# One low part per expert job made by GpSimd instead of VectorE, in a two-layer hybrid model with a mixture of experts

## The chip, the cores and the metric

The kernel runs on one core of a Trainium2 chip. The metric is the device time of one execution in microseconds (us); 2% decides the verdict faster, same or slower, and the chances of the prediction go by 0.2%. Engine names in the profile: PE is TensorE (matmul), DVE is VectorE, ACT is ScalarE, POOL is GpSimd, SP is SyncE, which here issues the loads of the weights.

## The reference, cut to what matters

256 tokens of width 1024 go through two layers. Each layer has a mixer of four parts (a recurrent one, a dilated attention, a latent attention and a gated linear recurrence), and then a feed-forward part: dense in the first layer, eight experts in the second. The change touches only the experts:

```python
def moe_swiglu(h, w_router, w1, w3, w2):
    logits = (h @ w_router).astype(jnp.float32)
    top_v, top_i = lax.top_k(logits, TOP_K)            # 2 of 8 experts
    gates = jax.nn.softmax(top_v, axis=-1)
    combine = jnp.sum(jax.nn.one_hot(top_i, N_EXPERTS, dtype=jnp.float32) * gates[..., None], axis=-2)
    out = jnp.zeros_like(h)
    for e in range(N_EXPERTS):
        out = out + combine[..., e:e + 1].astype(h.dtype) * swiglu(h, w1[e], w3[e], w2[e])
    return out
```

`swiglu(h, w1, w3, w2)` is `(silu(h @ w1) * (h @ w3)) @ w2`, with an expert width of 3584. Everything is float32.

## The kernel before, in words

**Float32 from three matmuls.** Each float32 operand is split in a high part, which TensorE takes at full speed, and a low part, the rest. A product is then high times high, high times low and low times high. So each piece of weights needs two passes after it has landed: ScalarE writes the high part `wh` (`split_high`, L448 to L454), and VectorE writes the low part `wl` as the weights minus `wh` (`split_low`, L456 to L459). Both are tiles of 128 x 2048, in four buffers.

**Jobs and stages.** The experts run as jobs of up to 128 tokens; this input makes eight jobs. A job has 14 pairs of chunks of the expert's width, numbered 0 to 13, and each pair has three stages of 1 MB of weights: two up stages (w1 and w3, one for each half of the 1024 inputs) and one down stage (w2). The matmuls of the up stages are L383, those of the down stages L408, 12 per stage. Between them a pair is gated: ScalarE takes the silu (L480), VectorE multiplies it with the other half (L522, `gate`), PE turns the result (L396), ScalarE makes its high part `gh` (L493) and VectorE its low part `gl` (L531). In one step PE does up stage 0 of a pair, the turn of the pair ahead, up stage 1, and the down stage of the pair ahead.

**The order around a boundary.** The engines are programmed apart, each with its own order written out by hand, and wait for each other through semaphores. `w_high` and `w_split` count the high and the low parts made; `stage_used` the stages that PE has done; `gated` and `g_split` the gates and their low parts. Between two jobs the orders are:

- VectorE (L937 to L949): the low part of the first up stage of the next job (`up(0, 0)`, L940), then `dve_end_a` with `gl` of pair 12, the low part of the last down stage and the gate of pair 13, then `gl` of pair 13, the low parts of the next job's gathered rows (L905), and the low parts of the next stages.
- ScalarE (L825 to L836): the same order with the high parts.
- PE (L773 to L782): up stage 1 of pair 13, the down stage of pair 12, the turn of pair 13, the gather of the next job's rows (8 transposes of `xrow`), the last down stage, and the up stages of the next job. The last down stage waits until `w_split` counts both the low part of the next job's first stage and its own (`pe_down`, L401).
- GpSimd (L991 to L994): the load of the next job's rows (L982), and the store of the finished job's rows (L986), which waits until ScalarE has copied them.

**The ring.** The weights land in seven slots. SP issues the loads in order, each as soon as the low part of the stage that had the slot seven stages before is counted in `w_split` (`stages`, L1025 to L1034).

After the last job GpSimd scales and adds the rows of the other jobs (L1007, L1008) while VectorE makes the low parts of the last job.

Of the kernel before, what the change touches and what calls it, by code (L numbers as in the profile page):

```python
# [21 lines left out]
F32 = mybir.dt.float32  # L22
# [4 lines left out]
ALU = mybir.AluOpType  # L27
# [40 lines left out]
SLOTS = 7  # L68
# [78 lines left out]
def program(nc, A, out):  # L147
    ctx = ExitStack()
    with ctx:
# [10 lines left out]
        def sem(name):  # L160
            if name not in sems:
                sems[name] = ctx.enter_context(nc.semaphore(name))
            return sems[name]
# [76 lines left out]
        wh = sb("wh", [P, 4, 8 * T], F32R)  # L240
        wl = sb("wl", [P, 4, 8 * T], F32R)
# [63 lines left out]
        def flat_slot(slot):  # L305
            return slot_of(slot).rearrange("p k t -> p (k t)")
# [16 lines left out]
        class Run:  # L323
# [7 lines left out]
            def up(self, m, part):  # L331
                if isinstance(m, int) and m == 0:
                    if self.follows and part == 0:
                        return self.stages - 1, 3
                    return self.stages + part, part
                return self.stages + 3 * m - 1 + part, (2, 0)[part]
# [111 lines left out]
        def split_high(act, run, i, buf, used=None):  # L448

            stage = run.stages + i  # L450
            wait(act, "stage_used", stage - 2 if used is None else used)
            slot, n = run.place(i)
            act.wait_ge(sem(f"w_ready{slot}"), n)
            nc.scalar.activation(wh[:, buf], flat_slot(slot), ACT.Copy).then_inc(sem("w_high"), 1)  # L454

        def split_low(dve, run, i, buf, used=None):  # L456
            dve.wait_ge(sem("w_high"), run.stages + i + 1)
# [398 lines left out]
        def dve_moe(dve, settle, tt_, ts, stt, recip):  # L856
# [80 lines left out]
            with dve.Fori(1, n_jobs) as j:  # L937
                run, nxt = job(j - 1), job(j, True)
                up, down = splitter(dve, split_low, nxt)
                up(0, 0)  # L940
                dve_end_a(dve, run, True)
                dve_gated_low(dve, run, last)
                gathered(j)
                up(0, 1)
                up(1, 0)
                up(1, 1)
                dve_gate(dve, nxt, 0, 0)
                down(0)
                dve_steps(dve, nxt)  # L949
            j = last_job(dve)  # L950
            run = job(j)
# [19 lines left out]
        def pool_moe(pool, settle):  # L971
            pool.wait_ge(sem("zero_filled"), 16)
            pool.wait_ge(sem("h_copied"), 4)
            pool.wait_ge(sem("slots_ready"), 1)
            for tt in range(TT):
                for i in range(2):
                    pool.indirect_dma_start(job_x, bass.IndirectOffsetOnAxis(ap=sidx[:, 2 * tt + i:2 * tt + i + 1], axis=0),
                                            hrows()[:, tt], None).then_inc(sem("rows_placed"), 16)
            pool.wait_ge(sem("rows_placed"), 32 * TT)

            def load(j):
                pool.dma_start(xrow[:], job_x[bass.ds(j * C, C), :]).then_inc(sem("x_loaded"), 16)  # L982

            def store(j):
                pool.wait_ge(sem("acc_copied"), 2 * j + 2)
                pool.dma_start(job_y[bass.ds(j * C, C), :], yj[:]).then_inc(sem("y_stored"), 16)  # L986

            pool.dma_start(fin, A["final_norm"].rearrange("(a d) -> a d", a=1).broadcast_to([P, D])
                           ).then_inc(sem("fin_in"), 16)
            n_jobs = jobs_of(pool)  # L990
            with pool.Fori(1, n_jobs) as j:  # L991
                pool.wait_ge(sem("gathered"), 2 * j)
                load(j)
                store(j - 1)  # L994
            j = last_job(pool)
            pool.wait_ge(sem("y_stored"), 16 * j + 16)
            settle(nc.gpsimd.tensor_tensor(ssq[:], R("gate", 0, TT), R("gate", 0, TT), ALU.mult))
            for tt in range(TT):
                for i in range(2):
                    pool.indirect_dma_start(yrow(tt, i), None, job_y,  # L1000
                                            bass.IndirectOffsetOnAxis(ap=sidx[:, 2 * tt + i:2 * tt + i + 1], axis=0)
                                            ).then_inc(sem("y_rows"), 16)
            pool.wait_ge(sem("y_rows"), 32 * TT)
            for tt in range(TT):
                for i in range(2):
                    y = yrow(tt, i)
                    settle(nc.gpsimd.tensor_scalar(y, y, choice("gate")[:, i, tt:tt + 1], None, ALU.mult))  # L1007
                    settle(nc.gpsimd.tensor_tensor(xtok()[:, tt], xtok()[:, tt], y, ALU.add), "rows_summed")  # L1008


        @block.sync
        def _(sp):
            def load(slot, dst, src):
                sp.dma_start(dst, src).then_inc(sem(f"w_ready{slot}"), 16)

            def mixer_unit(layer, u):
                slot = u % RING_M
                if u < NU - 1:
                    load(slot, flat_slot(slot), A["w_in"][layer, u])
                elif u == NU - 1:  # L1020
                    load(slot, flat_slot(slot)[:, 0:KT * UNITS[u][1]], A["w_in_end"][layer])
                else:
                    load(slot, flat_slot(slot), A["w_out"][layer, u - NU])

            def stages(run, w, row, at, after_mixer=0):  # L1025
                for i in at:
                    slot, _ = run.place(i)
                    if after_mixer and i < SLOTS:

                        last = last_unit(slot) if slot < RING_M else NU  # L1030
                        sp.wait_ge(sem("out_used"), 2 * NO * (after_mixer - 1) + NO + last - NU + 1)
                    else:
                        sp.wait_ge(sem("w_split"), run.stages + i - SLOTS + 1)
                    load(slot, flat_slot(slot), w[bass.ds(row + i * P, P), :])  # L1034

            sp.dma_start(const[:, 0:NFIRST], A["const"][:, 0:NFIRST]).then_inc(sem("first_in"), 16)
            for b in range(4):
                sp.dma_start(proj[:, 0:KT].rearrange("p (a b) t -> p a (b t)", a=TT)[:, :, b * T:(b + 1) * T],
                             A["x"][0].rearrange("(a p) d -> p a d", p=P)[:, :, b * T:(b + 1) * T]
                             ).then_inc(sem(f"x_in{b}"), 16)  # L1040
            for layer in range(DEPTH):
                for u in range(LU):
                    slot = u % RING_M
                    if u >= RING_M:

                        sp.wait_ge(sem("unit_used"), layer * NU + u - RING_M + 1)
                    elif layer:

                        sp.wait_ge(sem("w_split"), dense.last_split(slot))
                    mixer_unit(layer, u)  # L1050
                    if layer == 0 and u == 1:
                        sp.dma_start(const[:, NFIRST:NCONST], A["const"][:, NFIRST:NCONST]).then_inc(sem("const_in"), 16)
                if layer == 0:
                    stages(dense, A["ffn_w"], 0, range(3 * PAIRS_D), 1)


            def expert(i):
                return sp.value_load(jt[0:1, bass.ds(i, 1)], min_val=0, max_val=NE - 1) * (3 * PAIRS_E * P)

            end = 3 * PAIRS_E - 1  # L1060
            stages(job(0), A["moe_w"], 0, range(end), 2)
            n_jobs = jobs_of(sp)
            with sp.Fori(1, n_jobs) as j:
                row, prev = expert(j), expert(j - 1)
                run = job(j)
                slot, _ = run.place(-1)
                sp.wait_ge(sem("w_split"), run.stages - SLOTS)
                load(slot, flat_slot(slot), A["moe_w"][bass.ds(row, P), :])
                slot, _ = run.place(0)
                sp.wait_ge(sem("w_split"), run.stages - SLOTS + 1)  # L1070
                load(slot, flat_slot(slot), A["moe_w"][bass.ds(prev + end * P, P), :])
                stages(run, A["moe_w"], row, range(1, end))
            j = last_job(sp)
            stages(job(j), A["moe_w"], expert(j), (end,))

            for tt in range(TT):
                sp.wait_ge(sem("out_ready"), tt + 1)
                sp.dma_start(out[0][tt * P:(tt + 1) * P, :], hrows()[:, tt]).then_inc(sem("out_stored"), 16)
            sp.wait_ge(sem("out_stored"), 16 * TT)
# [1089 lines left out]
```

## Time and profile before

| | us |
|---|---|
| median of 3 runs | 1719.46 (1718.02 to 1720.07) |
| profiled execution | 1719.11 |
| its span in the trace | 1717.5 |
| PE busy | 1593.9 (93%) |
| VectorE busy | 1322.9 (77%) |
| ScalarE busy | 1047.4 (61%) |
| GpSimd busy | 147.9 (9%) |
| `wl` of L458, 369 on VectorE | 853.5, 2.318 each |
| `wh` of L454, 369 on ScalarE | 705.6, 1.914 each |

Busy shares are means over the whole span; the expert jobs are its right half. The chain that ended last has PE for 79% of the span and VectorE for 11%. A matmul's recorded 0.39 us holds its way through the array; in a dense stretch the next one starts 0.23 us later.

### The profile page before, as it was taken

To read this page: it belongs to the slowest core of one execution; us is meant where nothing else is said; L and a number is where in the kernel's file an instruction comes from. 1 tells how busy PE (TensorE), PEld (TensorE's weight loads), DVE (VectorE), ACT (ScalarE), POOL (GpSimd) and SP (SyncE) were. 2 spreads that over 40 slices of the span, in tenths; PEclk is the share of its full clock that TensorE was granted. 3 is DMA by queue.
4 is the path that set the end of the run, shared out by engine and by line. 5 is a ranking of instruction groups with operands and counts; after the bars stand their busy time and mean duration, and the time that the engine had idled before them with its cause. 6 is when DMAs were issued, how large, how long until landed. Compare 5 with 4: busy or idle time off the path is not lost.

```text
span 1717.5 us, 25728 instructions
## 1 busy us (share of the span) xinstructions
PE 1593.9 (93%) x9284; PEld 1370.3 (80%) x9284; DVE 1322.9 (77%) x1204; ACT 1047.4 (61%) x1033; POOL 147.9 (9%) x154
## 2 busy tenths in 40 slices
PE   6978978999797897799999999999999999999997
PEld 5877868999796786778788788788788787887776
DVE  4888655444457875678888888888888888888997
ACT  4534344343445344467777777777777777777775
POOL 1152100000003320000000000000000000000720
PEclk8989998999999999799999999999999999999999
DMA  6429135553242200679999899999999999999993
GB/s 236 160 78 386 46 136 204 177 185 131 74 147 89 75 1 1 280 283 374 360 384 375 352 395 374 362 383 375 367 377 375 376 370 376 375 373 350 402 357 122
DMA packets 67974, 456.88 MB, mean 266 GB/s; under 512 B 7264, under 2 KB 8448, under 8 KB 16464
## 3 DMA queue, kind: packets, MB, share of 16 engines
q1 hardware_dynamic: 59696, 425.28, 64.3%
q0 software_dynamic: 8080, 30.84, 4.7%
q8 instruction: 33, 0.54, 0.1%
q14 instruction: 21, 0.17, 0.0%
q10 hardware_dynamic: 144, 0.05, 0.0%
HBM read 432.54 MB, written 23.59 MB: 266 GB/s over the span
## 4 chain that ended last, share of the span: by engine, by line
PE 79%; DVE 11%; ACT 4%; issue 4%; DMA 0%; DVEq 0%; SPq 0%; ACTq 0%
PE bank L383 32%; PE bank L408 17%; PE bank L386 8%; PE bank L1171 8%; PE bank L636 6%; PE bank L412 4%; DVE wl L458 2%; PE bank L396 1%; PE bank L668 1%; ACT wh L454 1%; DVE ml L623 1%; DVE hs L1915 1%; PE bank L1176 1%; DVE rw L1817 1%; ACT mh L617 1%
## 5 line engine op out<-in xcount | busy, mean ns | idle before, releaser
L458 DVE TENSOR_TENSOR wl<-ring,wh 128x2048 fp32r<-128x2048 f32 x369 | 853.5, 2318 | 180.4 <-ACT wh L454 177.6
L454 ACT ACTIVATE wh<-ring 128x2048 fp32r<-128x2048 f32 x369 | 705.6, 1914 | 120.0 <-PE bank L408 48.3
L383 PE MATMUL bank<-wh,xh 128*128 128x512 f32 x896 | 359.7, 401 | 4.6 <-DVE wl L458 3.1
L383 PE MATMUL bank<-wh,xl 128*128 128x512 f32 x896 | 350.6, 391 | 0.0
L383 PE MATMUL bank<-wl,xh 128*128 128x512 f32 x896 | 349.1, 390 | 0.0
L383 PEld LDWEIGHTS bank<-wh,xh 128*128 128x128 f32 x896 | 168.4, 188 | 37.5 <-DVE wl L458 3.8
L383 PEld LDWEIGHTS bank<-wh,xl 128*128 128x128 f32 x896 | 168.1, 188 | 37.1
L383 PEld LDWEIGHTS bank<-wl,xh 128*128 128x128 f32 x896 | 168.7, 188 | 32.5
L408 PE MATMUL bank<-wh,gh 128*128 128x512 f32 x448 | 176.7, 394 | 13.6 <-DVE gl L531 12.6
L408 PE MATMUL bank<-wh,gl 128*128 128x512 f32 x448 | 175.1, 391 | 0.0
L408 PE MATMUL bank<-wl,gh 128*128 128x512 f32 x448 | 175.1, 391 | 0.0
L480 ACT ACTIVATE silu<-bank,const 128x256 f32<-128x256 f32 x134 | 62.3, 473 | 113.2 <-PE bank L383 72.2
L636 PE MATMUL bank<-xh,mh 128*128 128x256 f32 x336 | 101.3, 302 | 32.2 <-DVE xl L587 17.5
L493 ACT ACTIVATE gh<-bank 128x256 fp32r<-128x256 f32 x112 | 42.9, 383 | 123.0 <-PE bank L396 123.0
L617 ACT ACTIVATE mh<-ring 128x1024 fp32r<-128x1024 f32 (+1 forms) x52 | 52.8, 1024 | 101.3 <-PE bank L636 101.1
L408 PEld LDWEIGHTS bank<-wh,gh 128*128 128x128 f32 x448 | 84.4, 188 | 36.3 <-DVE gl L531 16.5
L386 PE MATMUL bank<-xh,wh 128*128 128x256 f32 x352 | 101.0, 287 | 5.3 <-DVE xl L587 5.3
L623 DVE TENSOR_TENSOR ml<-ring,mh 128x1024 fp32r<-128x1024 f32 (+1 forms) x52 | 61.7, 1200 | 55.7 <-ACT mh L617 55.0
L386 PE MATMUL bank<-xh,wl 128*128 128x256 f32 x352 | 100.8, 286 | 0.0
L386 PE MATMUL bank<-xl,wh 128*128 128x256 f32 x352 | 100.8, 286 | 0.0
L408 PEld LDWEIGHTS bank<-wh,gl 128*128 128x128 f32 x448 | 84.5, 189 | 17.8
L636 PE MATMUL bank<-xh,ml 128*128 128x256 f32 x336 | 98.6, 294 | 0.0
(321 smaller groups left out, 2476.0 us busy)
## 6 DMA issues: line engine op xcount, KB each, us to landing
ring<-in_moe_w SPq DMA_DIRECT2D x336, 1024.0 KB, 5.0
ring<-in_ffn_w SPq DMA_DIRECT2D x33, 1024.0 KB, 4.8
ring<-in_w_in SPq DMA_DIRECT2D x24, 1024.0 KB, 4.9
ring<-in_w_out SPq DMA_DIRECT2D x8, 1024.0 KB, 4.9
job_x<-xrow POOLq DMA_DIRECT2D x1, 8192.0 KB, 27.8
job_y<-xrow POOLq DMA_DIRECT2D x1, 8192.0 KB, 46.4
xrow<-job_x POOLq DMA_DIRECT2D x7, 512.0 KB, 9.8
job_y<-yj POOLq DMA_DIRECT2D x7, 512.0 KB, 5.8
```

Source lines behind the costliest of these rows:

```text
L383: ins = nc.tensor.matmul(up_bank(run, par, 0)[:], x[:, 0:C], w[b][:, k], **kw)
L386: ins = nc.tensor.matmul(up_bank(run, par, item)[:, kind * T:(kind + 1) * T], w[b][:, k, at:at + P], x, **kw)
L408: ins = nc.tensor.matmul(bank[2 + o][:], g[:, a, 0:C], w[b][:, a, o * 512:(o + 1) * 512], start=first and a == 0 and g is gh and b == 0, s ...
L412: ins = nc.tensor.matmul(bank[2 + o // 2][:, o % 2 * T:(o % 2 + 1) * T], w[b][:, a, o * P:(o + 1) * P], g[:, a], start=False, stop=False, ...
L454: nc.scalar.activation(wh[:, buf], flat_slot(slot), ACT.Copy).then_inc(sem("w_high"), 1)
L458: nc.vector.tensor_tensor(wl[:, buf], flat_slot(run.place(i)[0]), wh[:, buf].bitcast(F32), ALU.subtract).then_inc(sem("w_split"), 1)
L480: nc.scalar.activation(silu[:, item], up_bank(run, par, item)[:, 0:T], ACT.Silu, bias=cst("zero")).then_inc(sem("silu_done"), 1)
L493: nc.scalar.activation(o, i, ACT.Copy).then_inc(sem("g_high"), 1)
L617: nc.scalar.activation(mh[:, part, :, 0:n], unit_weights(u)[:, 4 * part:4 * part + 4, 0:n], ACT.Copy).then_inc(sem("unit_high"), 1)
L623: nc.vector.tensor_tensor(ml[:, part, :, 0:n], unit_weights(u)[:, 4 * part:4 * part + 4, 0:n], mh[:, part, :, 0:n].bitcast(F32), ALU.subtr ...
L636: ins = nc.tensor.matmul(o[:, c * T:(c + 1) * T], l, r, start=part == c == k == n == 0, stop=part == 1 and k == 3 and n == 2, skip_group_c ...
L1171: ins = nc.tensor.matmul(o, l, r, start=start, stop=stop)
```

## The change

GpSimd makes the low part of the first up stage of each job but the first. VectorE no longer makes it, and before it makes the next low part it waits until that one is counted. GpSimd does it between its load and its store, when the high part is there and all the low parts ahead of it are counted. As GpSimd's low part and VectorE's of the last down stage can now come in either order, SP waits for both before it refills the slot of the first stage.

```diff
+        def split_low_pool(pool, run, i, buf, used=None):
+            pool.wait_ge(sem("w_high"), run.stages + i + 1)
+            pool.wait_ge(sem("w_split"), run.stages + i)
+            nc.gpsimd.tensor_tensor(wl[:, buf], flat_slot(run.place(i)[0]), wh[:, buf].bitcast(F32), ALU.subtract
+                                    ).then_inc(sem("w_split"), 1)
+
         def split_low(dve, run, i, buf, used=None):
...
                 run, nxt = job(j - 1), job(j, True)
                 up, down = splitter(dve, split_low, nxt)
-                up(0, 0)
                 dve_end_a(dve, run, True)
                 dve_gated_low(dve, run, last)
                 gathered(j)
+                dve.wait_ge(sem("w_split"), nxt.stages + 1)
                 up(0, 1)
...
                 pool.wait_ge(sem("gathered"), 2 * j)
                 load(j)
+                splitter(pool, split_low_pool, job(j, True))[0](0, 0)
                 store(j - 1)
...
-            def stages(run, w, row, at, after_mixer=0):
+            def stages(run, w, row, at, after_mixer=0, paired=None):
...
-                        sp.wait_ge(sem("w_split"), run.stages + i - SLOTS + 1)
+                        sp.wait_ge(sem("w_split"), run.stages + i - SLOTS + 1 + (i == paired))
...
-                stages(run, A["moe_w"], row, range(1, end))
+                stages(run, A["moe_w"], row, range(1, end), paired=SLOTS - 1)
```

## Rows read from the trace of the kernel before

**Rows 1.** The page: TensorE's granted clock, tenths of full speed, 40 slices.

```profile
PEclk8989998999999999799999999999999999999999
```

**Rows 2.** Waits of the DMA queue, 720 to 1690 us: total us, times, longest us.

```profile
SPq L1014 <- DVE wl L458: 768.6, 319, 22.4
```

**Rows 3.** Chain of waits, 720 to 1690 us: start us, us, what.

```profile
970.49 3.02 PE bank L408 x12
...
1574.17 3.02 PE bank L408 x12
```

**Rows 4.** Timeline of PE around a boundary: start us, us, engine, line, operation, count, idle before.

```profile
957.74 0.38 PE L396 MATMUL bank<-const,gate 128*128 128x128 f32 x2
...
966.17 0.38 PE L396 MATMUL bank<-const,gate 128*128 128x128 f32 x2
...
968.93 0.39 PE L383 MATMUL bank<-wh,xl 128*128 128x512 f32 x1
970.49 0.50 PE L408 MATMUL bank<-wh,gh 128*128 128x512 f32 x1 [1.17 <-DVE gl L531]
...
973.34 0.38 PE L396 MATMUL bank<-const,gate 128*128 128x128 f32 x2
...
974.73 0.50 PE L408 MATMUL bank<-wh,gh 128*128 128x512 f32 x1
```

**Rows 5.** Timeline of VectorE at the same boundary.

```profile
967.81 2.29 DVE L458 TENSOR_TENSOR wl<-ring,wh 128x2048 fp32r<-128x2048 f32 x1
970.01 0.42 DVE L531 TENSOR_TENSOR gl<-bank,gh 128x256 fp32r<-128x256 f32 x1
970.35 2.28 DVE L458 TENSOR_TENSOR wl<-ring,wh 128x2048 fp32r<-128x2048 f32 x1
972.54 0.42 DVE L522 TENSOR_TENSOR gate<-bank,silu 128x256 f32<-128x256 f32 x1
974.25 0.42 DVE L531 TENSOR_TENSOR gl<-bank,gh 128x256 fp32r<-128x256 f32 x1 [1.29 <-ACT gh L493]
```

**Rows 6.** Timeline of ScalarE at the same boundary.

```profile
967.27 0.36 ACT L493 ACTIVATE gh<-bank 128x256 fp32r<-128x256 f32 x1
967.53 1.91 ACT L454 ACTIVATE wh<-ring 128x2048 fp32r<-128x2048 f32 x1
```

**Rows 7.** Timeline of GpSimd in the last job.

```profile
1624.23 6.89 POOL L1007 TENSOR_SCALAR wide<-wide,rt 128x1024 f32<-128x1024 f32 x1
1631.20 2.60 POOL L1008 TENSOR_TENSOR hT<-hT,wide 128x1024 f32<-128x1024 f32 x1
```

**Rows 8.** Timeline of VectorE in the last job, beside rows 7.

```profile
1628.74 2.79 DVE L458 TENSOR_TENSOR wl<-ring,wh 128x2048 fp32r<-128x2048 f32 x1
1631.45 0.41 DVE L522 TENSOR_TENSOR gate<-bank,silu 128x256 f32<-128x256 f32 x1
1631.79 4.16 DVE L458 TENSOR_TENSOR wl<-ring,wh 128x2048 fp32r<-128x2048 f32 x1
```

**Rows 9.** Timeline of GpSimd in the first mixer.

```profile
149.43 1.09 POOL L1164 TENSOR_TENSOR mtm<-rw,const 128x512 f32<-128x512 f32 x1 [7.78 <-PE bank L1171]
```

**Rows 10.** Stretches: us, busy us (count) of each engine, granted clock, DMA share, GB/s.

```profile
221.00:230.00 9.00, 6.37 (x54) 5.97 (x53) 6.60 (x7) 7.09 (x14) 0.00 (x0) 1.00 0.00 1
681.60:688.40 6.80, 4.77 (x21) 4.37 (x22) 3.06 (x4) 0.86 (x2) 0.00 (x0) 0.50 0.01 2
746.40:749.80 3.40, 3.40 (x10) 2.65 (x9) 3.40 (x3) 0.00 (x0) 0.00 (x0) 0.50 0.39 106
```

**Rows 11.** Timeline of PE: work that followed an idle time, with that time.

```profile
225.72 0.55 PE L1176 MATMUL bank<-const,ssb 128*128 128x128 f32 x3 [2.63 <-ACT ssb L1583]
...
682.22 1.11 PE L1176 MATMUL bank<-const,pin 128*128 128x128 f32 x4 [3.45 <-DVE pin L1811]
...
745.48 0.47 PE L408 MATMUL bank<-wh,gh 128*128 128x512 f32 x1 [2.37 <-DVE gl L531]
```

**Rows 12.** The page, DMA issues: count, KB each, us from issue to landing.

```profile
ring<-in_moe_w SPq DMA_DIRECT2D x336, 1024.0 KB, 5.0
```

## The prediction

> **What bounds the kernel now.** First the page's slices: TensorE's granted clock is at its full level through the right half, the expert jobs [rows 1]. Then the waits of the DMA queue there: it waits for VectorE's `wl` 319 times [rows 2], that is, loads wait for free slots, the weights come early and TensorE sets the pace. Then the chain of waits, which in the expert jobs is PE work almost without a break: the matmuls behind the break of each boundary between jobs come at 970.49 and, five boundaries on, at 1574.17, 120.74 us apart with the same 3.02 us [rows 3]. So I work out one boundary, 960 to 978 us, and take it seven times. Last the timeline of that boundary on each engine. In the steady part two matmul steps start 8.43 us apart (957.74 and 966.17) and leave no gap [rows 4]. At the boundary they leave one. The last matmul of the last up stage starts at 968.93, the next would follow 0.23 us later, at 969.16, and starts at 970.49 [rows 4]. It waited for `gl` of chunk pair 12, which VectorE ran at 970.01, straight behind a `wl` at 967.81 [rows 5]. That `wl` is the low part that the change moves: the first stage of the next job, needed only by the matmuls behind the last down stage's. Below, D12 and D13 are the down stages of pairs 12 and 13; D13 is the last.
>
> Behind it the chain through VectorE is: low part of D13 at 970.35, gate at 972.54, then on PE the turn of the gate at 973.34, ScalarE's `gh`, `gl` at 974.25, and D13's matmuls at 974.73 [rows 4, 5].
>
> **The change, part by part.**
>
> *VectorE loses the moved low part.* That is 2.29 us at each of 7 boundaries [rows 5]. ScalarE's `gh` of pair 12 ends at 967.63 (967.27 + 0.36) [rows 6], the low part ahead ends at about 967.9, so `gl` runs 967.9 to 968.3. D12's matmuls then start at 969.16, and the 1.33 us before them (970.49 - 969.16) are gone. They end at about 971.9 (12 at 0.23 us). What is late next is the gate of pair 13: behind D13's low part, whose high part ScalarE makes at 967.53 for 1.91 us, to 969.44 [rows 6]. Without any disturbance VectorE runs D13's low part 969.5 to 971.75 and the gate to 972.1; the turn follows at 972.15, and D13's matmuls 1.39 us behind the turn, as now (974.73 - 973.34), at 973.5. That would be 1.2 us per boundary.
>
> *GpSimd gains a 128x2048 subtraction.* It waits for the high part of the first stage and for the low part of D12, so it starts at about 968.0 (0.1 us from signal to start, an estimate; `gl` ending at 974.67 lets PE start at 974.73 [rows 4, 5]). The trace has no such size on this engine. At 128x512 one takes 1.09 us [rows 9]. At 128x1024 one issued at 1631.20 ends at 1633.80 [rows 7], but VectorE's `wl` of 1628.74 + 2.79 ran until 1631.53 [rows 8], so its own time is 2.27 us. The step from 512 to 1024 is 1.18 us; two more such steps give 2.27 + 2.36 = 4.6 us. Ends: 4.4 us, four times the 1.09, and 5.2 us, twice the 2.60 us with its wait. I take 4.6 us, so it ends at 972.6. The Trainium skill, "GPSIMD Engine Reference", section "Elementwise — side-by-side cycle accounting", gives 4497 ns for a two-input fp32 operation of 2048 elements; by it the end would come 0.1 us sooner and the sum would be 0.7 us smaller.
>
> *VectorE and GpSimd meet.* This decides. D13's low part (both inputs in SBUF) becomes ready at 969.5, in the middle of GpSimd's 968.0 to 972.6. The nearest row is the same VectorE instruction in the last job: issued at 1631.79, while GpSimd's tensor_tensor of 1631.20 to 1633.80 runs, it takes 4.16 us instead of 2.29 and ends at 1635.95, 2.15 us after GpSimd [rows 7, 8]. It did nothing in between. The gate at 1631.45, with one input in PSUM, takes 0.41 us under the same GpSimd work [rows 8], so `gate` and `gl` aren't held up. I take full exclusion: D13's low part ends at 972.6 + 2.15 = 974.8, the gate (it starts 0.08 us before that end, as now, and takes 0.42) at 975.1, the turn at 975.2, D13's matmuls at 975.2 + 1.39 = 976.6. Now they start at 974.73. So a boundary gets 1.85 us longer, and seven 13.0 us. The ends of GpSimd's time give 1.65 and 2.45 us per boundary, 11.6 and 17 us. Below, with no exclusion at all, stands the gain of 1.2 us of rival 2.
>
> The Trainium skill, "SBUF — State Buffer", section "Who interferes with whom", says that of two such instructions the one issued first keeps the shared port and the other blocks fully. The tensor_tensor row above agrees, and by the rule the sum is the same 13.0 us. A tensor_scalar of GpSimd, issued at 1624.23, took 6.89 us [rows 7]: there the one issued first seems to have lost, against the rule.
>
> *The clock.* TensorE now stands idle from about 972.1 (end of D12's last matmul) to 975.2, 3.1 us, once per boundary. Between 225 and 746 us the trace has eight idle times of 2.3 to 3.5 us that began at the full clock, the first of 2.63 us, the last of 2.37 us [rows 11]. Around the first the clock stays at 1.00; behind the 3.45 us ahead of 682.22 it is 0.50 for 6.8 us, and behind the last 0.50 for 3.4 us [rows 10, 11], which is the lower level of 1.2 GHz. In all, six of the eight were followed by it. In dense work, the last of them, it cost half of its 3.4 us, 1.7 us. The ends are 0 and 7 x 1.7 = 12 us. I take 5 of 7 boundaries: 8.5 us, less a little, since the first part of it can fall on the short wait before D13's matmuls: 8 us.
>
> *The queues.* GpSimd's store of the job's rows comes behind the subtraction, but waits for copies after D13 anyway, and its load of the next rows is issued ahead of it. The slot of the first stage is freed when both low parts are done, 974.8 instead of 970.1, 4.7 us later; SP's later loads queue behind that one. Cover: a slot is refilled 7 stages ahead, 7 x 8.43 / 3 = 19.7 us, of which the landing takes 5.0 us [rows 12], the high part 1.9 and the low part 2.3: some 10 us are left, so I cost it at nothing. VectorE's added wait stands behind its lows of the gathered rows, at about 977, when the count has long been reached: nothing. With the cover gone each would cost at most the 4.7 us.
>
> *Sum.* 13.0 + 8 = 21 us. TensorE runs without a gap in the job between, so nothing is won back. From the profiled execution's own 1719.1 us (1717.5 of span): 1740. It lies 0.35 us under the median of the three runs, which is nothing here.
>
> **Rivals.**
>
> 1. *Exclusion, but the clock holds.* For it: the 2.63 us of idle without a drop [rows 10, 11]. Against it: the 2.37 us with one. Time: 1719.1 + 13.0 = 1732.
>
> 2. *Faster: the two engines don't exclude each other here.* If D13's low part runs in its 2.3 us beside GpSimd, D13's matmuls start at 973.5, 1.2 us earlier, at 7 boundaries: 1719.1 - 8.4 = 1710.7. It holds as long as GpSimd ends before 973.5, that is, takes less than 5.5 us. Against it: the 4.16 us row. For it: that row is of another pair of tiles.
>
> 3. *No change: GpSimd yields.* If VectorE gets the port at 969.5 and GpSimd goes on at 971.75, it ends at 974.9, and D13's matmuls, which wait for both low parts, start at 974.95: 0.2 us late, 1719.1 + 1.5 = 1720.6. For it: GpSimd's tensor_scalar issued at 1624.23, with one tensor to read, took 6.89 us beside VectorE's lows [rows 7], so it was kept waiting. Against it: the tensor_tensor, which kept its place.
>
> 4. *GpSimd is much slower,* 6 us or more with this output type, which no row shows on it: at least 3.2 us per boundary and a low clock at all seven: 1719.1 + 22 + 12 = 1753.
>
> **How the numbers follow.** Forecast (exclusion, and a low clock after most boundaries) 0.62, 1740 with its own range of 1734 to 1748; rival 1 0.19; rival 2 0.09; rival 3 0.06; rival 4 0.04. A measurement tells 0.2%, 3.4 us, from no change. Rival 2 is faster; rival 3 the same; the rest slower, 0.85. The range of 1724 to 1748 leaves out rivals 2 to 4 for the most part, 0.19.
>
> **What would show it.** In the profile after: 7 subtractions on GpSimd of 4 to 5 us, starting with VectorE's `gl` of pair 12; D12's matmuls without a gap before them; D13's low part of about 5.3 us (from 969.5 to 974.8 here) instead of 2.3; 3 us of idle ahead of the turn; a granted clock of 0.5 for some 3.4 us behind most boundaries; 123.5 us or so from one boundary to the next instead of 120.7. I am wrong if D13's low part keeps its 2.3 us, or if PE does not wait at the turn.

## The result: 1.5% slower, 1743.15 us against 1718.74

The kernel after takes 1743.15 us (median of 4 runs, 1741.98 to 1744.21); the kernel before took 1718.74 us beside it. The ratio is 1.0146, 95% interval [1.0134, 1.0158]: 24 us lost. That is under the 2% of the verdict, so it counts as the same, but it is clear of the noise. The profiled execution has a span of 1740.3 us where that of before had 1717.5.

The page of the kernel after, first the granted clock by slices (as in [rows 1]), then the groups of the two subtractions: count | busy us, mean ns | idle before, releaser.

```profile
PEclk9999988999899998899999999999999999999999
...
L464 DVE TENSOR_TENSOR wl<-ring,wh 128x2048 fp32r<-128x2048 f32 x362 | 858.2, 2374 | 196.3 <-ACT wh L454 192.9
...
L459 POOL TENSOR_TENSOR wl<-ring,wh 128x2048 fp32r<-128x2048 f32 x7 | 32.6, 4659 | 747.9 <-DVE wl L464 747.9
```

VectorE has seven low parts fewer (362 for 369), and yet its `wl` is busy for 858.2 us instead of 853.5. GpSimd's seven take 4.66 us each. The waits of the expert jobs, 720 to 1712 us, hold a line that the kernel before did not have there (total us, times, longest us):

```profile
PE bank L396 <- DVE gate L528: 22.5, 7, 3.2
```

TensorE now waits seven times, 3.2 us each, at the turn of the gate of pair 13. The same boundary as in [rows 4 to 6], on the clock of this execution. VectorE first:

```profile
969.11 0.41 DVE L537 TENSOR_TENSOR gl<-bank,gh 128x256 fp32r<-128x256 f32 x1
970.77 5.31 DVE L464 TENSOR_TENSOR wl<-ring,wh 128x2048 fp32r<-128x2048 f32 x1 [1.25 <-ACT wh L454]
976.00 0.41 DVE L528 TENSOR_TENSOR gate<-bank,silu 128x256 f32<-128x256 f32 x1
977.77 0.42 DVE L537 TENSOR_TENSOR gl<-bank,gh 128x256 fp32r<-128x256 f32 x1 [1.35 <-ACT gh L499]
```

GpSimd:

```profile
969.28 4.65 POOL L459 TENSOR_TENSOR wl<-ring,wh 128x2048 fp32r<-128x2048 f32 x1 [105.78 <-DVE wl L464]
```

PE:

```profile
970.23 0.39 PE L383 MATMUL bank<-wh,xl 128*128 128x512 f32 x1
970.46 0.39 PE L408 MATMUL bank<-wh,gh 128*128 128x512 f32 x1
...
976.55 0.69 PE L396 MATMUL bank<-const,gate 128*128 128x128 f32 x2 [3.21 <-DVE gate L528]
977.03 1.92 PE L1183 MATMUL bank<-const,xrow 128*128 128x128 f32 x8
978.60 0.78 PE L408 MATMUL bank<-wh,gh 128*128 128x512 f32 x1
```

The stall that the change aimed at is gone: D12's matmuls follow the last up stage in 0.23 us (970.23 to 970.46). Then GpSimd's subtraction runs from 969.28 to 973.93. D13's low part is issued in its middle, at 970.77, takes 5.31 us instead of 2.28, and ends at 976.08, 2.15 us after GpSimd. Gate, turn and D13's matmuls come behind it. The eight transposes of the gather took 1.04 us before; here they take 1.92, in a stretch with a granted clock of 0.50. The row of before:

```profile
973.56 1.04 PE L1176 MATMUL bank<-const,xrow 128*128 128x128 f32 x8
```

Stretches of the kernel after (columns as in [rows 10]): behind the four boundaries with 3.4 us of low clock, and behind the three with 6.8.

```profile
853.60:857.00 3.40, 3.30 (x9) 2.48 (x8) 2.25 (x4) 2.62 (x3) 0.00 (x0) 0.50 0.94 386
976.50:979.90 3.40, 3.35 (x13) 3.17 (x14) 1.41 (x3) 1.90 (x4) 0.00 (x0) 0.50 0.70 253
1099.30:1106.20 6.90, 5.78 (x19) 5.02 (x20) 3.71 (x6) 3.38 (x4) 0.00 (x0) 0.51 0.72 275
1225.60:1229.00 3.40, 3.40 (x14) 3.11 (x14) 1.74 (x3) 2.24 (x4) 0.00 (x0) 0.50 0.77 277
1348.50:1355.30 6.80, 5.92 (x19) 5.15 (x20) 3.61 (x6) 3.38 (x4) 0.00 (x0) 0.50 0.79 288
1474.80:1478.20 3.40, 3.40 (x15) 3.01 (x13) 1.81 (x3) 2.53 (x4) 0.00 (x0) 0.50 0.83 306
1597.70:1604.50 6.80, 6.05 (x20) 5.18 (x21) 3.61 (x6) 3.38 (x4) 0.00 (x0) 0.50 0.80 301
```

From one gather to the next the timeline now has 123.9 to 124.9 us, 124.37 in the mean, instead of 120.74: 3.63 us more per boundary, 25.4 us for seven. The span grew by 22.8 us only, in the main since the work ahead of the boundaries happened to be 2.1 us quicker: the matmuls of [rows 11] that began at 745.48 begin at 743.42 here, and the change touches nothing ahead of them.

### The profile page after: what moved, and what is told of

It reads as the page before. It is cut to its first block, busy times and chain, and to the rows that moved or that the text cites. A ratio compares the mean times of both kernels' runs of the same rounds, so it can differ in the third digit from the quotient of the medians.

```text
span 1740.3 us, 25735 instructions
## 1 busy us (share of the span) xinstructions
PE 1607.7 (92%) x9284; PEld 1383.9 (80%) x9284; DVE 1328.4 (76%) x1197; ACT 1048.1 (60%) x1033; POOL 181.7 (10%) x161
## 4 chain that ended last, share of the span: by engine, by line
PE 78%; DVE 10%; issue 6%; ACT 5%; DMA 0%; ACTq 0%; DVEq 0%; SPq 0%
PE bank L383 32%; PE bank L408 16%; PE bank L1178 8%; PE bank L386 7%; PE bank L642 6%; PE bank L412 4%; ACT wh L454 2%; PE bank L396 1%; PE bank L1183 1%; PE bank L674 1%; DVE wl L464 1%; DVE ml L629 1%; DVE hs L1922 1%; DVE rw L1824 1%; ACT mh L623 1%
## 5 line engine op out<-in xcount | busy, mean ns | idle before, releaser
L464 DVE TENSOR_TENSOR wl<-ring,wh 128x2048 fp32r<-128x2048 f32 x362 | 858.2, 2374 | 196.3 <-ACT wh L454 192.9
L623 ACT ACTIVATE mh<-ring 128x1024 fp32r<-128x1024 f32 (+1 forms) x52 | 52.8, 1024 | 99.7 <-PE bank L642 99.5
L459 POOL TENSOR_TENSOR wl<-ring,wh 128x2048 fp32r<-128x2048 f32 x7 | 32.6, 4659 | 747.9 <-DVE wl L464 747.9
L408 PEld LDWEIGHTS bank<-wl,gh 128*128 128x128 f32 x448 | 86.8, 194 | 18.0
```

Of the source, the lines that this page charges most:

```text
L408: ins = nc.tensor.matmul(bank[2 + o][:], g[:, a, 0:C], w[b][:, a, o * 512:(o + 1) * 512], start=first and a == 0 and g is gh and b == 0, s ...
L464: nc.vector.tensor_tensor(wl[:, buf], flat_slot(run.place(i)[0]), wh[:, buf].bitcast(F32), ALU.subtract).then_inc(sem("w_split"), 1)
L623: nc.scalar.activation(mh[:, part, :, 0:n], unit_weights(u)[:, 4 * part:4 * part + 4, 0:n], ACT.Copy).then_inc(sem("unit_high"), 1)
```

## The experiments

The theory: GpSimd's subtraction keeps VectorE's instruction with two SBUF inputs out until it ends, which makes the gate late, and the idle that follows brings TensorE's clock down. The rivals: any GpSimd work there would do it; GpSimd's length does not matter; VectorE has no room for it anywhere; the clock costs nothing of its own. Each run has the time of the kernel before beside it: 1719.2 us for e1 to e4, 1718.2 us for e5 to e7 and after_again, 1718.74 us for after.

| run | us | ratio to before, 95% interval | gather to gather, us |
|---|---|---|---|
| before | 1719.2 and 1718.2 | 1 | 120.74 |
| after | 1743.15 | 1.0146 [1.0134, 1.0158] | 124.37 |
| after_again | 1745.2 | 1.0151 [1.0135, 1.0166] | 124.35 |
| e1_pool_fill | 1710.09 | 0.9947 [0.9932, 0.9963] | 119.70 |
| e2_half | 1716.93 | 0.9989 [0.9980, 0.9999] | 120.47 |
| e3_pool_behind | 1711.31 | 0.9958 [0.9944, 0.9971] | 119.95 |
| e4_dve_late | 1711.83 | 0.9961 [0.9947, 0.9974] | 120.10 |
| e5_pe_filled | 1733.0 | 1.0083 [1.0067, 1.0098] | 122.76 |
| e6_one_input | 1712.86 | 0.9970 [0.9959, 0.9980] | 120.22 |
| e7_dve_halves | 1710.28 | 0.9951 [0.9938, 0.9965] | 119.69 |

The last column is the sharper measure. The matmuls of [rows 11] that began at 745.48 begin anywhere from 742.4 to 746.6 us in these ten profiled executions, though no edit changes anything ahead of them, so some 3 us of a difference in time can come from there. Seven times the column's difference to before is 7.3 us won for e1, 1.9 for e2, 5.5 for e3, 4.5 for e4, 3.6 for e6 and 7.4 for e7; the times themselves say 9.1, 2.3, 7.9, 7.4, 5.3 and 7.9.

**e1: GpSimd writes instead of subtracting.**

```diff
-            nc.gpsimd.tensor_tensor(wl[:, buf], flat_slot(run.place(i)[0]), wh[:, buf].bitcast(F32), ALU.subtract
-                                    ).then_inc(sem("w_split"), 1)
+            nc.gpsimd.tensor_tensor(wl[:, buf, 0:2], ..., ALU.subtract)
+            for k in range(2):
+                nc.gpsimd.memset(wide[:, 4 * k:4 * k + 4], 0.0)
+            nc.gpsimd.memset(wl[:, buf, 2:8 * T].bitcast(F32), 0.0).then_inc(sem("w_split"), 1)
```

> GpSimd fills instead of subtracting: it writes about as long as before (two fills of 128x1024 elsewhere, then one of the low part, near 4 us), but reads almost nothing from SBUF. The low part of the next job's first stage is left out (zeros). Theory (the low part of the last down stage, D13, is kept out while GpSimd reads SBUF with its subtraction): D13's low part keeps its 2.3 us, its matmuls start 1.2 us earlier than before the change at each of 7 boundaries: 1718.7 - 8.4 = 1710. Rival (any GpSimd work at that place holds VectorE off, or the new waits cost the time): D13's low part takes 4 to 5 us, and the time is 1728 to 1740.

Measured: 1710.09 us. GpSimd's timeline, then VectorE's, at the same boundary:

```profile
965.17 0.19 POOL L459 TENSOR_TENSOR wl<-ring,wh 128x2 fp32r<-128x2 f32 x1 [105.85 <-DVE wl L466]
965.31 1.84 POOL L461 MEMSET wide<- 128x1024 f32 x2
967.10 1.80 POOL L462 MEMSET wl<- 128x2046 f32 x1
```

```profile
966.66 2.29 DVE L466 TENSOR_TENSOR wl<-ring,wh 128x2048 fp32r<-128x2048 f32 x1 [1.25 <-ACT wh L454]
```

D13's low part starts in the middle of GpSimd's 3.7 us and takes its 2.29 us. All semaphores and waits of the change are there, and GpSimd works throughout, so neither is what costs. What the fills leave out is the reads of SBUF; e6 puts reads back. The Trainium skill, "SBUF — State Buffer", section "Who interferes with whom", states this: a VectorE instruction with two SBUF inputs contends with a GpSimd instruction that reads SBUF and not with one that only writes. The timelines agree: 2.29 us beside the fills here, 5.31 us beside the subtraction in the kernel after.

**e2: half the length.** GpSimd subtracts 1024 columns and fills the other 1024.

```diff
...
+            half, rest = slice(0, 4 * T), slice(4 * T, 8 * T)
+            nc.gpsimd.tensor_tensor(wl[:, buf, half], ...[:, half], wh[:, buf, half].bitcast(F32), ALU.subtract)
+            nc.gpsimd.memset(wl[:, buf, rest].bitcast(F32), 0.0).then_inc(sem("w_split"), 1)
```

> GpSimd subtracts only half of the columns and then fills the other half with zeros (that half of the low part is left out). Theory (VectorE is held off for as long as GpSimd's subtraction runs): GpSimd's 2.3 us end at 970.3 on the clock of the boundary before, D13's low part ends 2.15 us later, at 972.45 instead of 974.8, and D13's matmuls start at 974.25, 0.5 us before those of the kernel before: 1718.7 - 3.4 = 1715, with no low clock. Rival 1 (the length of GpSimd's work doesn't matter, its presence does): 1735 to 1743. Rival 2 (no exclusion): 1710.

Measured: 1716.93 us. GpSimd, then VectorE:

```profile
966.85 2.41 POOL L460 TENSOR_TENSOR wl<-ring,wh 128x1024 fp32r<-128x1024 f32 x1 [105.78 <-DVE wl L466]
969.22 0.95 POOL L462 MEMSET wl<- 128x1024 f32 x1
```

```profile
968.35 3.07 DVE L466 TENSOR_TENSOR wl<-ring,wh 128x2048 fp32r<-128x2048 f32 x1 [1.25 <-ACT wh L454]
```

GpSimd's subtraction ends at 969.26 and D13's low part at 971.42, 2.16 us later; the fill behind holds nothing up. The delay follows the length of the subtraction. The kernel is 1.9 us slower than the 1715 that I expected: GpSimd's half takes 2.41 us, not 2.27 (1.0 us over seven boundaries), and D13's first matmul, at 973.33, comes 1.91 us behind the low part, not 1.80 (0.8 us).

**e3: the same subtraction, one step later.** GpSimd waits for D13's low part, D13's matmuls no longer wait for GpSimd's, and the first matmuls of the next job do. The whole reference is computed.

```diff
-            pool.wait_ge(sem("w_split"), run.stages + i)
+            pool.wait_ge(sem("w_split"), run.stages + i + 1)
...
-            pe.wait_ge(sem("w_split"), stage + 1)
+            pe.wait_ge(sem("w_split"), stage + 1 + (run.follows and part == 0 and isinstance(m, int) and m == 0))
...
-            pe.wait_ge(sem("w_split"), stage + 1)
+            pe.wait_ge(sem("w_split"), stage + 1 - followed)
```

> The whole computation, with GpSimd's subtraction started one step later: behind D13's low part, in a stretch in which VectorE works on PSUM inputs; PE's last down stage no longer waits for it, the next job's first stage does. Theory (only the place of the collision costs): D13's matmuls start at 973.5 instead of 974.73, GpSimd ends at 976.5, 0.3 us after PE would want its result, so 0.9 us per boundary are won: 1718.7 - 6.3 = 1712.4. Rival (4.7 us of GpSimd cost VectorE 4.7 us wherever they stand, since VectorE is 77% busy): 1730 or more.

Measured: 1711.31 us, 0.4% less than before (0.3% by the gathers). GpSimd, then VectorE, then PE:

```profile
969.02 4.64 POOL L459 TENSOR_TENSOR wl<-ring,wh 128x2048 fp32r<-128x2048 f32 x1 [109.97 <-DVE wl L464]
```

```profile
966.58 2.29 DVE L464 TENSOR_TENSOR wl<-ring,wh 128x2048 fp32r<-128x2048 f32 x1 [1.24 <-ACT wh L454]
968.79 0.42 DVE L528 TENSOR_TENSOR gate<-bank,silu 128x256 f32<-128x256 f32 x1
970.31 0.42 DVE L537 TENSOR_TENSOR gl<-bank,gh 128x256 fp32r<-128x256 f32 x1 [1.10 <-ACT gh L499]
970.88 1.29 DVE L911 TENSOR_TENSOR xl<-bank,xh 128x512 fp32r<-128x512 f32 x2
973.78 4.49 DVE L464 TENSOR_TENSOR wl<-ring,wh 128x2048 fp32r<-128x2048 f32 x2 [1.61 <-POOL wl L459]
```

```profile
973.41 0.39 PE L408 MATMUL bank<-wh,gl 128*128 128x512 f32 x1
973.79 0.49 PE L383 MATMUL bank<-wh,xh 128*128 128x512 f32 x1
```

GpSimd's 4.64 us are as long as ever, but VectorE works on PSUM inputs beside them (gate, `gl`, `xl` at their usual lengths), and its next subtraction, which by the change has to wait for GpSimd's through `w_split`, starts after 1.61 us of idle. The next job's first matmul follows D13's last in 0.38 us instead of 0.23. So it is the place that cost the time, not the move to GpSimd.

**e4: VectorE itself, later.** No GpSimd; the same PE waits as in e3, and the low part between the two of the gathered rows.

```diff
-                splitter(pool, split_low_pool, job(j, True))[0](0, 0)
...
-                gathered(j)
-                dve.wait_ge(sem("w_split"), nxt.stages + 1)
+                gathered(j, lambda: up(0, 0))
...
```

> The whole computation, without GpSimd: VectorE makes the same low part itself, but later, between the two low parts of the next job's gathered rows. Theory (the place of the 2.29 us on VectorE was the only loss of the kernel before): D13's matmuls start 1.2 us earlier, the next job's first stage some 0.3 us and its second some 0.15 us late: 0.75 us per boundary won, 1718.7 - 5.2 = 1713.5. Rival (VectorE's total work sets the boundary, not its order): 1718 to 1719.

Measured: 1711.83 us, level with e3. From gather to gather 0.64 us are won, a little less than the 0.75 expected; that the time lies 1.7 us under the expected 1713.5 all the same comes from outside of the boundaries. The load on VectorE is that of the kernel before, so the order, with the waits that go with it, gives these 0.64 us; e7 shows how much more of the gap of 1.33 us it can give.

**e5: TensorE kept busy.** 13 matmuls ahead of the turn, in the kernel after.

```diff
+                for n in range(13):
+                    nc.tensor.matmul(bank[7][:], xh[:, 0, 0:C], xh[:, 0:4, 0:C], start=True, stop=True, skip_group_check=True)
                 pe_turn_gated(pe, run, last)
```

> The kernel after, with 13 extra matmuls of 128x512 into an unused PSUM bank in front of the turn of the last pair, so that TensorE works for 2.95 us of its 3.2 us of idle there. Nothing else changes, and nothing reads the bank. Theory (each boundary loses 1.95 us to VectorE being held off, and the other 1.7 us of the 3.63 us to the granted clock of 0.50 behind the idle): no low clock at the boundaries, 120.74 + 1.95 = 122.7 us from one to the next, 1731 to 1733. Rival (the whole 3.63 us come from late low parts, and the low clock falls into waits): still 124.4 us, 1743, or more by the extra work.

> The kernel after once more, beside the others of this call: 1742 to 1744, a low clock behind the seven boundaries, for 3.4 us at some and 6.8 us at others.

Measured: 1733.0 us. The kernel after took 1745.2 us beside it, 1.2 us above what was expected, with the same seven low clocks. PE around the boundary, then VectorE's low part of D13, then the stretch around it:

```profile
974.09 3.11 PE L782 MATMUL bank<-xh 128*128 128x512 f32 x13
977.50 0.43 PE L396 MATMUL bank<-const,gate 128*128 128x128 f32 x2 [0.30 <-DVE gate L528]
977.77 1.04 PE L1185 MATMUL bank<-const,xrow 128*128 128x128 f32 x8
978.94 0.50 PE L408 MATMUL bank<-wh,gh 128*128 128x512 f32 x1
```

```profile
971.68 5.35 DVE L464 TENSOR_TENSOR wl<-ring,wh 128x2048 fp32r<-128x2048 f32 x1 [1.25 <-ACT wh L454]
```

```profile
970.00:985.00 15.00, 14.56 (x68) 11.68 (x67) 11.12 (x9) 8.34 (x10) 4.70 (x1) 1.00 0.71 272
```

D13's low part is still held (5.35 us), the turn still waits for the gate, but the clock stays at 1.00 and the gather takes 1.04 us again. From gather to gather it is 122.76 us: exclusion costs 2.0 us per boundary, net of what the freed D12 wins (3.1 us against the 119.70 of e1), and the clock the other 1.6. Adding 91 useless matmuls made the kernel after 12 us faster; it stays 15 us behind the kernel before.

**e6: GpSimd reads with one input.** Three copies in place of the subtraction, behind one of two columns as in e1; the moved low part gets the data of the high part.

```diff
...
+            for k in range(2):
+                nc.gpsimd.tensor_copy(wide[:, 4 * k:4 * k + 4].rearrange(...), hT[:, 4 * k:4 * k + 4].rearrange(...))
+            nc.gpsimd.tensor_copy(wl[:, buf, 2:8 * T], wh[:, buf, 2:8 * T].bitcast(F32)).then_inc(sem("w_split"), 1)
```

> GpSimd copies instead of subtracting: three instructions with one input in SBUF (two of 128x1024 between other tiles, one of 128x2046 from the high part into the low part, which is wrong data for it), together 4 to 4.5 us from the same start. Theory A (exclusion for one instruction at a time, and who waits gets the port next): D13's low part is held until the second copy ends at about 970.4, ends at 972.6, and the third copy comes behind it and ends at about 974.8, so D13's matmuls start 0.2 us late: 1720. Theory B (GpSimd keeps the port from instruction to instruction): as the kernel after, 1735 to 1743. Theory C (only an instruction with two SBUF inputs on GpSimd excludes VectorE): D13's low part keeps 2.3 us, 1710 to 1712.

Measured: 1712.86 us, a miss by 7 us for theory A, whose order of events nevertheless came. GpSimd, then VectorE:

```profile
964.52 2.01 POOL L461 COPY wide<-hT 128x1024 f32<-128x1024 f32 x2
966.49 3.94 POOL L462 CAST wl<-wh 128x2046 fp32r<-128x2046 f32 x1
```

```profile
965.87 2.81 DVE L466 TENSOR_TENSOR wl<-ring,wh 128x2048 fp32r<-128x2048 f32 x1 [1.24 <-ACT wh L454]
```

The low part issued at 965.87 waits for the second copy to end at 966.53 and ends 2.15 us later, at 968.68. The third copy, recorded from 966.49, ends at 970.43, 1.75 us after that. It is as long as the first two together, which took 2.01 us, and is recorded with 3.94: it waited in its turn. By the time alone theory C, 1710 to 1712, lies nearest; what speaks against it is D13's low part, 2.81 or 2.82 us at all seven boundaries instead of its 2.3. So a GpSimd instruction with one input excludes too, and VectorE, waiting, gets its turn between two of GpSimd's. The second copy works on tiles (`hT`, `wide`) that VectorE's subtraction does not touch, so no shared tile is needed. Theory A's price was wrong because the copies are shorter than I put them: VectorE is held 0.5 us only, and GpSimd is done just before `gl` of pair 13 ends, so nothing waits for it.

**e7: VectorE in two halves.** From e4: one half of the low part ahead of `gl` of pair 13, one behind it.

```diff
...
+                half_low(dve, nxt, -1, 0)
                 dve_gated_low(dve, run, last)
-                gathered(j, lambda: up(0, 0))
+                half_low(dve, nxt, -1, 1)
+                gathered(j)
```

> The whole computation, without GpSimd: VectorE makes the low part of the next job's first stage in two halves of 1.2 us, one in its idle time between the gate of the last pair and gl of it (1.1 us there), one straight behind that gl. Theory (the first stage's matmuls waited 0.4 us for the late low part in the run with one late low part): they start without a wait, and a boundary is as long as in the run with fills, 119.7 us: 1710. Rival (the first half pushes gl, and the last down stage, back by more than is won): 1713 or more.

Measured: 1710.28 us, 0.5% less than before (0.4% by the gathers). VectorE, then PE:

```profile
970.03 0.42 DVE L535 TENSOR_TENSOR gate<-bank,silu 128x256 f32<-128x256 f32 x1
970.36 1.22 DVE L470 TENSOR_TENSOR wl<-ring,wh 128x1024 fp32r<-128x1024 f32 x1
971.55 0.42 DVE L544 TENSOR_TENSOR gl<-bank,gh 128x256 fp32r<-128x256 f32 x1
971.89 1.21 DVE L470 TENSOR_TENSOR wl<-ring,wh 128x1024 fp32r<-128x1024 f32 x1
```

```profile
974.65 0.39 PE L408 MATMUL bank<-wh,gl 128*128 128x512 f32 x1
974.88 0.39 PE L383 MATMUL bank<-wh,xh 128*128 128x512 f32 x1
```

The next job's first matmul follows D13's last in 0.23 us. The boundary is as short as in e1, where the low part is left out: VectorE had the room all along. e7, e3 and e4 all beat both kernels; the times of e7 and e3 lie within each other's intervals, and from gather to gather e7 is 0.26 us shorter.

## Why the prediction was right

- *The moved low part frees D12's matmuls*: the 1.33 us are gone, as worked out. Undisturbed, that is worth 1.04 us per boundary (e1) against the 1.2 forecast.
- *GpSimd's length*: 4.66 us against 4.6. It came out so near partly by luck: e2's 1024 columns took 2.41 us where the working had 2.27, and the other 1024 then 2.25 where it had 2.36.
- *Exclusion*: D13's low part ends 2.15 us after GpSimd (5.31 us against about 5.3), as in [rows 7, 8]. e1, e2 and e3 show it by the kind of access, the length and the place. Term: 13.0 us; e5 gives 2.0 us a boundary, 14. Rival 2 (no exclusion) and rival 3 (GpSimd yields) did not come. What spoke for rival 3, the tensor_scalar of 6.89 us in [rows 7], was misread in part: it was not the one issued first, as the last section shows.
- *The clock*: the idle is 3.2 us against 3.1. The drop is a term of its own: e5 takes it away and lands at 1733.0 us, where rival 1, exclusion without a drop, had 1732. This term was mis-sized: 8 us, measured 1.6 x 7 = 11. I let five of seven boundaries pay 1.7 us; all seven fell, and three of them for 6.8 us. The price of one was near by a mixture: against e5, intervals behind a short low clock are 1.1 to 1.6 us longer, those behind a long one 2.1.
- *The queues*: nothing in the expert jobs of the kernel after has ScalarE's `wh` waiting for a load, so the late slot cost nothing, as costed.
- *Sum*: 14 + 11 = 25 us of boundaries against the 21 forecast; both terms came out larger than forecast, the clock's the most.

## What to carry to other kernels

Before an operation goes to GpSimd, lay it on VectorE's timeline: here GpSimd's subtraction kept a VectorE instruction with two SBUF inputs out until it ended, so what counts is what VectorE does in those 4.7 us, not how busy it is overall; beside work on PSUM it cost little (e3: 0.25 us per boundary against e1). When an instruction early in an engine's order delays an urgent one, first try to move it in that order (e4, e7): that won as much as the second engine did. And price an added idle of TensorE above its length, where the trace shows the clock falling behind idles of that size (here 3.2 us of idle and another 1.6 us, in the mean, for the clock).

## What the hardware showed that I had not expected

The same idle of 3.21 us was followed by 3.4 us of low clock at four boundaries and 6.8 us at three, in the same pattern in both profiled executions of the kernel after (the third, fifth and seventh are long). What decides it stays open. GpSimd's fills ran at full length beside VectorE's subtraction (1.80 and 2.29 us in e1), while its copies with one input did not (e6).

The tensor_scalar of [rows 7], issued at 1624.23 in the kernel before, does not fit the rest. GpSimd's instruction ahead of it, then the pair of VectorE subtractions that it met:

```profile
1621.53 2.60 POOL L1008 TENSOR_TENSOR hT<-hT,xT 128x1024 f32<-128x1024 f32 x1
1622.12 6.37 DVE L458 TENSOR_TENSOR wl<-ring,wh 128x2048 fp32r<-128x2048 f32 x2
```

The first subtraction of the pair was issued at 1622.12, ahead of the tensor_scalar. From 1624.13, when the instruction ahead ended, to 1628.49, VectorE ran both subtractions without a pause, 4.36 us. So the tensor_scalar was kept waiting by one that was issued before it, but also by a second one. e6 shows the turn changing between two instructions of GpSimd; why it did not change between these two of VectorE stays open. Nor did the tensor_scalar keep VectorE out to its own end at 1631.12: the subtraction issued at 1628.74 [rows 8] took 2.79 us and ended 0.41 us after it, where behind a GpSimd subtraction it ends 2.15 us after.
